# Final norm moved into the last expert of an expert-choice MoE encoder layer, with the last expert's rows normed again and scattered

### What is the reference?

```python
def _rmsnorm(x, g):
    y = x32 * lax.rsqrt(jnp.mean(x32 * x32, axis=-1, keepdims=True) + EPS) * g
...
    g, idx = lax.top_k(aff.T, cap)
    xe = t[idx]
    hid = jax.nn.silu(jnp.einsum('ecd,edf->ecf', xe, w_gate)) * jnp.einsum('ecd,edf->ecf', xe, w_up)
    ye = jnp.einsum('ecf,efd->ecd', hid, w_down) * g[..., None]
    out = jnp.zeros_like(t).at[idx.reshape(-1)].add(ye.reshape(-1, D))
...
        h = h + _expert_choice(_rmsnorm(h, norm_ffn_g[i]), w_router[i], w_exp_gate[i], w_exp_up[i], w_exp_down[i])
    return _rmsnorm(h, norm_final_g)[:, N_META:]
```

### What was edited?

`stage_finish` is gone. During the last expert SyncE loads the seven row tiles of accS (with the sums of experts 0 to 14) into buffers that are free and into ring slots 0 and 1, ahead of the last two weight chunks, and loads the gain during expert 2. ScalarE and VectorE take the squares, roots and products of these tiles between and behind the weight splits, and SyncE stores the rows to the outputs. The last expert gathers its 100 rows of accS (in place of the gather that fetched rows of `ffn_rows`), adds its result to them, norms the sums, and two indirect DMAs put these rows over the outputs after all stores have landed; rows that don't belong to an output are dropped by a bound. The accumulating scatter of the last expert is gone. TensorE's body of the last expert stands outside the loop and no longer turns a next expert's rows.

```diff
-            link(nc.vector.tensor_tensor(g.slot_tok[0:SLOTS, E:E + 1], turned[:, 1, 0:1], second[0:SLOTS, 1, 0:1], ALU.add))
+            link(nc.vector.tensor_tensor(g.slot_tok[0:SLOTS, E:E + 1], turned[:, 1, E - 1:E], second[0:SLOTS, 1, E - 1:E], ALU.add))
...
+    NTOK = len(TOK_TILES)
+    LAST = (E - 1) * CHUNKS
+    stat = sb("final_stats", [P, 2 * NTOK + 5])
+    eps = sb("epsilon", [P, 1])
+    far = sb("row_past_end", [P, 2])
+    near = sb("row_number", [P, 3])
+    row_of = [sb("out_row", [P, 1], U32) for _ in range(2)]
+    gain = sb("final_gain", [P, D])
+    first_rows = sb("first_rows", [P, D])
+    def ring_part(k, i):
+        return ring[k][:, i * D:(i + 1) * D]
+    hf = [first_rows, ye] + [ring_part(0, i) for i in range(4)] + [ring_part(1, 0)]
+    early_junk = g.pp[3][:, :, :].rearrange("p a b -> p (a b)")
+    junk = ring_part(1, 3)
+    hrow, hgrow, orow = [ring_part(2, i) for i in range(3)]
+    GROUPS = ((0, 1), (2, 3, 4, 5), (6,))
+    def ring_free(eng, k):
+        eng.wait_ge(w_lo, 2 * (LAST + 6 + k + 1))
...
+    TURNS_LAST = [(2, "h", 0), (4, "h", 1), (6, "h", 2), (8, "h", 3)]
...
+                if n == LAST + CHUNKS - 2:
+                    sp.wait_ge(scat, 16 * (E - 1))
+                    for i in range(2):
+                        sp.dma_start(hf[i][:, :], g.accS[i * P:(i + 1) * P, :]).then_inc(fin0, 16)
+                    ring_free(sp, 0)
+                    sp.dma_start(ring[0][:, :].rearrange("p (k d) -> p k d", k=4), g.accS[2 * P:6 * P, :].rearrange("(k p) d -> p k d", p=P))\
+                      .then_inc(fin1, 16)
                 sp.wait_ge(w_lo, 2 * (n - RING + 1))
                 load_chunk(sp, g, n)
+                if n == 2 * CHUNKS:
+                    sp.dma_start(gain[:, :], g.io["norm_final_g"].partition_broadcast(P)).then_inc(fgain, 16)
+            ring_free(sp, 1)
+            sp.dma_start(hf[6][0:T - 6 * P, :], g.accS[6 * P:T, :]).then_inc(fin2, 16)
+            for k, dst, lo, hi in out_pieces:
+                sp.wait_ge(fdone, k + 1)
+                sp.dma_start(dst, hf[k][lo:hi, :]).then_inc(fout, 16)
...
-            for e in range(E):
+            for e in range(E - 1):
...
+            pool.wait_ge(nxt_set, E + 1)
+            pool.wait_ge(turned, NTURN * (E - 1) + 2)
+            gather(g.accS)
             pool.wait_ge(gath, 16 * (E + 1))
+            pool.wait_ge(frow, 5)
+            pool.wait_ge(fo0, 1)
+            pool.wait_ge(fo1, 1)
+            pool.wait_ge(fout, 16 * len(out_pieces))
+            for q, y in enumerate(g.out):
+                pool.indirect_dma_start(y[0, :, :], bass.IndirectOffsetOnAxis(ap=row_of[q][0:SLOTS, 0:1], axis=0), orow[0:SLOTS, :], None,
+                                        bounds_check=SEQS[q] - 1, oob_is_err=False).then_inc(fput, 16)
+            pool.wait_ge(fput, 32)
...
+                    if k == 8 and last:
+                        pe.wait_ge(fsq, 2)
...
-            with pe.Fori(0, E) as e:
-                body(e)
+            with pe.Fori(0, E - 1) as e:
+                body(e, False)
+            body(E - 1, True)
...
-                for k in range(2, CHUNKS + 2):
+                for k in range(2, CHUNKS if last else CHUNKS + 2):
                     slot_free(act, e, k, 0)
-                    if k < CHUNKS or not last:
-                        hi_of(e, k, 0)
+                    hi_of(e, k, 0)
+                    if last and k >= 10:
+                        square(3 if k == 10 else 5)
...
+                    if last and k == 7:
+                        square(0)
+                        square(1)
+                        root_of(0)
+                    if last and k in (9, 10):
+                        square(2 if k == 9 else 4)
+            def square(i):
+                m = TOK_TILES[i][1]
+                if i == 0:
+                    act.wait_ge(y_done, E)
+                    act.wait_ge(fconst, 2)
+                elif i == 2:
+                    ring_free(act, 1)
+                if i:
+                    act.wait_ge(fsq, i)
+                tile_in(act, i)
+                act.activation((early_junk if i < 2 else junk)[0:m, :], hf[i][0:m, :], ACT.Square, accum_out=stat[0:m, i:i + 1]).then_inc(fsq, 1)
+            def root_of(q):
+                a, b = GROUPS[q][0], GROUPS[q][-1] + 1
+                act.wait_ge(fsq, b)
+                act.activation(stat[:, NTOK + a:NTOK + b], stat[:, a:b], ACT.Sqrt, bias=eps[:, :], scale=1.0 / D).then_inc(froot, 1)
+            def finish():
+                root_of(1)
+                square(6)
+                root_of(2)
+                c = 2 * NTOK
+                for b in range(2):
+                    act.wait_ge(fh, b + 1)
+                    act.activation(junk[0:SLOTS, b * BANK:(b + 1) * BANK], hrow[0:SLOTS, b * BANK:(b + 1) * BANK], ACT.Square,
+                                   accum_out=stat[0:SLOTS, c + b:c + b + 1]).then_inc(frsq, 1)
+                act.wait_ge(frsum, 1)
+                act.activation(stat[0:SLOTS, c + 3:c + 4], stat[0:SLOTS, c + 2:c + 3], ACT.Sqrt, bias=eps[0:SLOTS, :], scale=1.0 / D)\
+                   .then_inc(frroot, 1)
+                act.wait_ge(frrs, 1)
+                act.wait_ge(fhgr, 2)
+                act.activation(orow[0:SLOTS, BANK:D], hgrow[0:SLOTS, BANK:D], ACT.Copy, scale=stat[0:SLOTS, c + 4:c + 5]).then_inc(fo1, 1)
...
+                    if last and k == 8:
+                        norm(0)
...
+            def norm(q):
+                a, b = NTOK + GROUPS[q][0], NTOK + GROUPS[q][-1] + 1
+                dve.wait_ge(froot, q + 1)
+                nc.vector.reciprocal(stat[:, a:b], stat[:, a:b]).then_inc(frs, 1)
+                dve.wait_ge(frs, q + 1)
+                if q == 0:
+                    dve.wait_ge(fgain, 16)
+                for i in GROUPS[q]:
+                    m = TOK_TILES[i][1]
+                    nc.vector.scalar_tensor_tensor(hf[i][0:m, :], hf[i][0:m, :], stat[0:m, NTOK + i:NTOK + i + 1], gain[0:m, :],
+                                                   ALU.mult, ALU.mult).then_inc(fdone, 1)
+            def finish():
+                norm(1)
+                norm(2)
+                c = 2 * NTOK
+                e = E - 1
+                dve.wait_ge(gath, 16 * e + 32)
+                nc.vector.tensor_copy(gcur[0:SLOTS, :], g.gate_w[0:SLOTS, bass.ds(e, 1)]).then_inc(cur_set, 1)
+                dve.wait_ge(cur_set, 2 * e + 1)
+                ring_free(dve, 2)
+                dve.wait_ge(used, 2 * CHUNKS * E)
+                for b in range(2):
+                    w = slice(b * BANK, (b + 1) * BANK)
+                    nc.vector.scalar_tensor_tensor(hrow[0:SLOTS, w], yb[b][0:SLOTS, :], gcur[0:SLOTS, :], xe[0:SLOTS, w],
+                                                   ALU.mult, ALU.add).then_inc(fh, 1)
+                for b in range(2):
+                    w = slice(b * BANK, (b + 1) * BANK)
+                    dve.wait_ge(fh, b + 1)
+                    nc.vector.tensor_tensor(hgrow[0:SLOTS, w], hrow[0:SLOTS, w], gain[0:SLOTS, w], ALU.mult).then_inc(fhgr, 1)
+                dve.wait_ge(frsq, 2)
+                nc.vector.tensor_tensor(stat[0:SLOTS, c + 2:c + 3], stat[0:SLOTS, c:c + 1], stat[0:SLOTS, c + 1:c + 2], ALU.add).then_inc(frsum, 1)
+                dve.wait_ge(frroot, 1)
+                nc.vector.reciprocal(stat[0:SLOTS, c + 4:c + 5], stat[0:SLOTS, c + 3:c + 4]).then_inc(frrs, 1)
+                dve.wait_ge(frrs, 1)
+                dve.wait_ge(fhgr, 1)
+                nc.vector.tensor_scalar(orow[0:SLOTS, 0:BANK], hgrow[0:SLOTS, 0:BANK], stat[0:SLOTS, c + 4:c + 5], None, ALU.mult)\
+                  .then_inc(fo0, 1)
...
-def stage_finish(g):
...
-        stage_finish(g)
-        g.sem.end_stage()
```

More of the change, by code:

```diff
@@ L1922, in stage_experts, with tile_in @@
         "ex_y_done ex_scattered")
+    (fin0, fin1, fin2, fgain, fconst, frow, fsq, froot, frs, fdone, fout, fh, fhgr, frsq, frsum, frroot, frrs, fo0, fo1, fput) = S(
+        "fi_in0 fi_in1 fi_in2 fi_gain fi_const fi_row fi_sq fi_root fi_rs fi_done fi_out fi_h fi_hgr fi_rsq fi_rsum "
+        "fi_rroot fi_rrs fi_o0 fi_o1 fi_put")
+    def tile_in(eng, i):
+        if i < 2:
+            eng.wait_ge(fin0, 32)
+        else:
+            eng.wait_ge(fin1 if i < 6 else fin2, 16)
+    out_pieces = []
+    for i, (t0, m) in enumerate(TOK_TILES):
+        for q, y in enumerate(g.out):
+            lo, hi = max(t0, STARTS[q] + N_META), min(t0 + m, STARTS[q] + LENS[q])
+            if lo < hi:
+                out_pieces.append((i, y[0, lo - STARTS[q] - N_META:hi - STARTS[q] - N_META, :], lo - t0, hi - t0))
     gb, ub, tb, yb = [g.ps[0], g.ps[1]], [g.ps[2], g.ps[3]], [g.ps[4], g.ps[5]], [g.ps[6], g.ps[7]]
@@ L1940, in _, with gather @@
             for n in range(AHEAD, E * CHUNKS):
+                if n == LAST + CHUNKS - 2:
[5 more added lines that the diff above has]
+                      .then_inc(fin1, 16)
                 sp.wait_ge(w_lo, 2 * (n - RING + 1))
                 load_chunk(sp, g, n)
```

(55 more changed lines are left out.)

### What does the profiler show before the change?

One profiled execution on the slowest core, in us unless ns is written; L12 is line 12 of the kernel. 1 busy time (PEld: TensorE's weight loads), 2 busy tenths in 40 slices (PEclk: granted clock), 3 DMA queues, 4 the chain that ended last, 5 costly groups with the idle time before them and its releaser, 6 DMA issues. The chain is left out here.

```text
span 2015.3 us, 25182 instructions
## 1 busy us (share of the span) xinstructions
PE 1853.8 (92%) x9294; PEld 1444.4 (72%) x9294; DVE 1422.7 (71%) x1433; ACT 1197.4 (59%) x1321; POOL 331.4 (16%) x219
## 2 busy tenths in 40 slices
PE   5999999969997979759999999999999999999992
PEld 5989777848886968537777777777777777777772
DVE  4664211127665562369999999999999999999993
ACT  4225656634443221237777777777777777777772
POOL 1124111135542230120011001001000110011010
PEclk8999999979998989879999999999999999999996
DMA  5332121164113744359999999999999999999974
GB/s 188 104 83 89 57 73 65 40 182 109 31 42 107 240 156 160 142 213 371 363 376 381 377 375 377 383 382 374 370 389 382 377 372 386 374 379 382 382 271 146
DMA packets 239110, 506.50 MB, mean 251 GB/s; under 512 B 20795, under 2 KB 55459, under 8 KB 238984
## 3 DMA queue, kind: packets, MB, share of 16 engines
q1 hardware_dynamic: 228536, 484.63, 66.7%
q0 software_dynamic: 10512, 21.05, 4.4%
HBM read 474.64 MB, written 31.00 MB: 251 GB/s over the span
## 5 line engine op out<-in xcount | busy, mean ns | idle before, releaser
L2056 DVE TENSOR_TENSOR we_lo<-w_ring,we_hi 128x2048 fp32r<-128x2048 f32 x380 | 860.3, 2287 | 77.5 <-ACT we_hi L2022 72.5
L2022 ACT ACTIVATE we_hi<-w_ring 128x2048 fp32r<-128x2048 f32 x380 | 724.6, 1915 | 98.8 <-PE bank L246 98.6
L244 PE MATMUL bank<-we_hi,gathered_turned_hi 128*100 128x512 f32 x1024 | 406.9, 397 | 1.4 <-DVE gathered_turned_lo L2060 1.4
L246 PE MATMUL bank<-we_hi,gathered_turned_lo 128*100 128x512 f32 x1024 | 403.1, 394 | 0.0
L245 PE MATMUL bank<-we_lo,gathered_turned_hi 128*100 128x512 f32 x1024 | 402.4, 393 | 0.0
L246 PEld LDWEIGHTS bank<-we_hi,gathered_turned_lo 128*100 128x100 f32 x1024 | 168.5, 165 | 69.6
L244 PEld LDWEIGHTS bank<-we_hi,gathered_turned_hi 128*100 128x100 f32 x1024 | 168.7, 165 | 65.7 <-issue 1.7
L245 PEld LDWEIGHTS bank<-we_lo,gathered_turned_hi 128*100 128x100 f32 x1024 | 168.5, 165 | 65.2
L244 PE MATMUL bank<-normed_hi,w_hi 128*128 128x400 f32 x544 | 199.3, 366 | 11.4 <-ACT gate_sig L635 6.9
L244 PE MATMUL bank<-we_hi,hidden_turned_hi 128*100 128x512 f32 x512 | 203.8, 398 | 0.0
L245 PE MATMUL bank<-we_lo,hidden_turned_hi 128*100 128x512 f32 x512 | 201.2, 393 | 0.0
(11 more groups left out here) (274 smaller groups left out, 2598.5 us busy)
## 6 DMA issues: line engine op xcount, KB each, us to landing
w_ring<-in_w_exp_gate SPq DMA_DIRECT2D x64, 2048.0 KB, 13.7
w_ring<-in_w_exp_up SPq DMA_DIRECT2D x64, 2048.0 KB, 13.2
w_ring<-in_w_exp_down SPq DMA_DIRECT2D x64, 2048.0 KB, 15.1
w_raw<-in_w_in SPq DMA_DIRECT2D x68, 256.0 KB, 4.1
gate_rows<-gate_sig SPq DMA_DIRECT2D x16, 400.0 KB, 2.5
sig_pair<-gate_rows SPq DMA_DIRECT2D x8, 800.0 KB, 5.0
hy_conv_rows<-u_conv SPq DMA_DIRECT2D x12, 400.5 KB, 3.3
w_out<-in_w_out SPq DMA_DIRECT2D x8, 512.0 KB, 8.0
```

The costliest lines, as they stand in the source:

```text
L244: nc.tensor.matmul(out, whi, xhi, start=first, stop=False)
L246: return nc.tensor.matmul(out, wlo, xhi, start=False, stop=last)
L2022: act.activation(whi[(2 * k + half) % 4][:, :], ring[k % RING][:, half * HC:(half + 1) * HC], ACT.Copy).then_inc(w_hi, 1)
L2056: nc.vector.tensor_tensor(wlo[u][:, :], ring[k % RING][:, half * HC:(half + 1) * HC], whi[u][:, :].bitcast(F32), ALU.subtract).then_inc(w_ ...
```

### How long did it take before?

| what | value |
|---|---|
| median of 3 runs | 2021.56 us (2019.93 to 2024.53) |
| the profiled execution's own time | 2017.06 us |
| its span | 2015.3 us |
| busy TensorE / VectorE / ScalarE / GpSimd | 1853.8 / 1422.7 / 1197.4 / 331.4 us |
| mean DMA rate over the span | 251 GB/s |
| granted TensorE clock, 1970 to 1980 us / 1990 to 2016 us of the span | 1.00 / 0.50 of full |

### What was predicted before the run?

The last expert keeps TensorE busy to about 1980 us, then a serial tail of 35.3 us follows. 18 us less there, 1 to 2 us of stall given back, make minus 17 us: 2004.5 us, range 1999 to 2011.

### Faster or slower?

Change in run time: -0.93%.

The changed kernel takes 2002.05 us (median of 4 runs, 2000.17 to 2004.04) against 2020.74 us before (median of 4, 2016.73 to 2024.53): ratio 0.9907, 95% interval 0.9895 to 0.9919, or 18.7 us between the medians.

The account below looks back on a forecast made before the run.

Parts of the forecast that it names:

- A tail of 35.3 us shrinks to 17 us: Behind TensorE's end at 1980 us: the serial tail of 35.3 us to 2015.3 would end at 1997, 18 us less.
- The two scatter issues: In the new tail, after the 100 rows' norm: two indirect issues at 1.6 us each, done at 1989.2 us.
- The 4 us for the 100 rows' own norm: In the new tail: adding the bank 1.5 us, square to scaling about 2.5 us, from 1982 to 1986.
- the forecast 7 to 8: End of the new tail: roughly 7 to 8 us from the second scatter's issue to the end at 1997.
- 1 to 2 us of stalled TensorE in the last expert: Inside the last expert: squares, table loads, products and late weight chunks would stall TensorE for 1 to 2 us.
- The sum: Whole kernel: 18 us less in the tail and 1 to 2 us of stall given back, together minus 17 us.
- Weight chunks that land just as they are needed: Last expert: the last two chunks, issued about 1944.6, land about 1961 to 1963, just as their splits start.
- The way to a slower kernel: Last expert and tail: TensorE starved over 10 us, scatters landing one after the other, end about 2027 us; slower 0.02.

### Why was the prediction right, and which step missed?

The measured gain has one main cause: the final stage of the kernel before, 22.0 us that stood alone behind everything, now overlaps the last expert. With that stage simply left out, the kernel before took 1999.15 us, 21.4 less than its 2020.5; the changed kernel takes 2002.05. The times below are from one trace of each kernel, counted from the start of the scatter after expert 14, up to which both kernels run at the same pace. The tail is what lies between the end of TensorE's last matmul and the end of the span.

- **A tail of 35.3 us shrinks to 17 us: right in kind, too careful.** It shrank from 35.4 to 15.0. VectorE was expected to finish the other tiles 2 us after TensorE; it then waited 0.3 us for TensorE. That is not because VectorE was early: it was expected to be free 66.7 us after the scatter and was so after 67.8, but TensorE ended at 67.9 where the tail was reckoned from 64.6. The two scatter issues took 1.04 and 1.01 us, where 1.6 each were forecast from the accumulating scatter. Against that, 1.1 us passed between the last scaling and the first issue and 0.3 us between the two issues, which were not in the sum. The 4 us for the 100 rows' own norm were met, and 7.4 us from the last issue to the end lie in the forecast 7 to 8.
- **1 to 2 us of stalled TensorE in the last expert: the step that missed.** Measured are 3.3 us net. The sum left out that TensorE no longer turns rows for a next expert (eight short matmuls less), which gave 0.8 us: the same stretch took 64.64 us before and 63.88 us with no norm work between the splits. So the delay itself is 4.0 us: a wait of 2.5 us for the fourth chunk of the hidden rows, and 1.4 us more because the matmuls behind it ran at half clock for some 3 us (the rest are small delays ahead of it). The half clock was not in the prediction at all.
- **What this delay cost the kernel.** Hardly anything by itself. VectorE was free for the last 100 rows at 67.8 us and waited 0.3 us there for TensorE; ahead of its last split it had waited 0.45 us for a half chunk that ScalarE in turn could not begin before TensorE freed a buffer. So I estimate that a TensorE on time would have brought at most 0.7 us; in the run with the two products one column wide TensorE ended 2.4 us earlier, and the time from the scatter to the end of the span fell by 0.5 us only. What costs is that the same work also made VectorE late: its last split ended 61.3 us after the scatter, against 58.3 before. In the five kernels with the moved norm, the time from the scatter to the end rises and falls with the moment at which VectorE takes up these rows (79.3 us with 64.5, 82.9 with 68.1, 85.1 with 70.2). The forecast had VectorE free 2 us after TensorE, so a stall of 1 to 2 us on TensorE should not have been added to its sum.
- **What made the delay.** Not ScalarE or VectorE alone: taking away ScalarE's two table loads (1.28 us each) left a wait of 1.4 us, taking away VectorE's two products left 0.9 us, and taking away both left none, with the squares still in place (one run each). The 0.9 us are mostly the row tiles, which landed late in that run and held ScalarE's first square by a microsecond; with that taken off I estimate 0.4 us (1.1 us without the table loads, by the same reckoning). The block on ScalarE (two squares, the first table load, the root) makes VectorE idle for 3.05 us, and the products then stand ahead of the split and the hidden chunk that TensorE needs. The second table load is not in this chain: VectorE took up the sigmoid behind it 3.9 us after it was done.
- **Weight chunks that land just as they are needed: no stall.** No split waited for a DMA, and with the same late loads but no norm work between the splits TensorE never waited. The DMA traffic ended at about 1969 us, and the split of the last chunk began at 1973.5. What did land late was not in the forecast: the first two row tiles, issued at 1932 us and needed at 1951.7 in the changed kernel, held ScalarE's first square for 0.18 and 0.94 us in two of the four traces with squares between the splits.
- **The sum.** Minus 18 and plus 1.5 were forecast (minus 16.5, rounded to 17), minus 20.4 and plus 3.3 measured from the same scatter on. Both terms were too small and their errors cancelled: minus 17.1 in the traces. In part they had to, as a later end of TensorE shortens the tail while VectorE is still busy; the rest is luck: 1.4 us of gaps around the scatters' issues, which were not in the sum, made up for issues that were 1.2 us shorter. The medians differ by 18.7 us, 1.6 more than the two traces, which is within the spread of single runs (up to 8 us); 2002.05 lies in the range of 1999 to 2011.
- **The way to a slower kernel** needed over 10 us of starved TensorE and two scatters one after the other. The second scatter was issued 1.3 us after the first, and not after its landing; the median of the two from issue to landing was 4.2 us.

Where the gain came from inside the change: with all squares, roots and products put behind the last split, but the rows loaded early and the last expert's rows normed and scattered over the outputs, the kernel took 2005.34 us. So some 15 us belong to the early loads, the overlapping stores and the scatter, barrier and reload that are gone from the path (0.8 us of them to the turns that TensorE no longer makes), and only 2 to 3 us to placing arithmetic between the splits: 2.2 us in the traces, 3.3 between the medians. No run parts the 15 us further.

On the table loads: the trace of the changed kernel has 1.28 us for each, and the root began 0.01 us after one ended (1954.03 + 1.28, then 1955.32). The Trainium skill (ScalarE: Activation LUTs, What ACT_TABLE_LOAD costs) gives about 1283 ns for the load, which this trace shows, and about 1380 ns of drain beside it, which these rows do not; the measurement decides, and 1.28 us is the price here.

### What carries over to other kernels?

A last stage that touches rows which are nearly final can run on all of them inside the stage before, if the few rows that still change are done again and written over; the price is the redo's own short chain, here 4 us of arithmetic and two scatters. Put the extra work of the helper engines where the engine that bounds the stage has its next operands already, and count what each helper's block delays on the next one: two delays that each look affordable add up along one chain. Of the 4.9 us of the final stage that remain (82.88 us against 78.02 with no final stage), leaving out the first root's table loads and two tiles' products gave back 3.5 us (79.34). A kernel that still has to make these products gets less: behind the last split they would take about 2.1 us more of VectorE, which comes last there (two of 1.28 us for two of 0.22), so I estimate 1.4 us for grouping the roots and moving the products. Leaving out the table loads alone gave 1.8 us, but there the products didn't have to wait for a true root. And look which engine comes last to the shared step at the end: a stall of the busiest engine costs little while another is later still.

### What did the hardware show that was not expected?

In the changed kernel a wait of 2.49 us on TensorE was followed by matmuls 0.43 us apart in place of 0.23, at a granted clock of 0.54 over 1969 to 1972 us; from the turn behind the wait to the last matmul it took 18.1 us, against 16.7 us without a wait. Waits of 1.40 us (without the table loads) and 0.88 us (without the two products) left the spacing where it was (16.7 us). The Trainium skill (TensorE: Matmul & The Clock Gate, Part 1, What's actually happening) ties this gate to how busy TensorE has lately been; the three runs agree with that in kind. In this one trace the clock so added 1.4 us, more than half as much again, to TensorE's own wait of 2.49 us; as told above, little of that reached the kernel's time. Whether other executions of the same kernel had it, no trace shows.

A scatter that only writes was issued in 1.04 us, the accumulating one at the end of the kernel before in 1.60 us, and that after expert 14, with weight loads under way, in 2.80 us. The plain one also drops rows by a bound, so what of this makes it shorter is not shown.
